# One transformer block: the mixer norm's factor moved behind w_in, with a rearranged passage to the expert gathers

### Which function is being tuned?

```python
def rmsnorm(x, g):
    return x * lax.rsqrt(jnp.mean(x * x, axis=-1, keepdims=True) + EPS) * g

# x (1, 256, 2048), everything float32; w_in (2048, 6168)
h = x
h = h + token_mixers(rmsnorm(h, norm_mix), w_in, ...)     # GLA and mLSTM heads: xn @ w_in, mixers, y @ w_out
h = h + peer_ffn(rmsnorm(h, norm_ffn), w_query, sub_keys, expert_u, expert_v)
gate = jax.nn.sigmoid(rmsnorm(h, norm_ple) @ w_ple_gate)
h = h + gate * (p @ w_ple)
return rmsnorm(h, norm_final)

def peer_ffn(...):                                        # for each block of 128 tokens
    q = (xb @ w_query).reshape(128, 8, 2, 128)            # 8 heads
    sc = jnp.einsum('thpd,hpkd->thpk', q, sub_keys)       # 128 keys a half
    sv, si = lax.top_k(sc, 16)                            # then the best 16 of the 16 x 16 sums
    top_s, idx = ...                                      # 16 experts of 16384 for each token and head
    g = jax.nn.softmax(top_s)
    a = jax.nn.gelu(jnp.einsum('thkd,td->thk', expert_u[idx], xb))
    return jnp.einsum('thk,thkd->td', g * a, expert_v[idx])
```

### What does the change do?

In the first stage raw tokens are transposed, and only the norm's gain is applied to them; the factor of each token is formed later and multiplied to the products of w_in (on VectorE for the first four chunks, on ScalarE in the copies out of the others) and to the small products. The gain alone of the parameters is transposed ahead, the others after slice 0. The first two slices order their products high by high, high by low, low by high. The second norm's squares are taken in two parts, the first head's query is formed for block 0 alone first, ScalarE takes over the scaling of the scores, and five queries instead of six are formed ahead of the gathers' sums. The first two groups of gathers have issue code of their own: twelve U rows, then four V rows of the first group each followed by a U row.

```diff
         PH_NO = {"A": 0, "B": 1, "G": 2}
-        EARLY = 6
+        EARLY = 5
+        AHEAD = 12
...
+    pool.wait_ge(hi_done, 2)
+    pool.wait_ge(lo_done, 1)
+    nc.gpsimd.tensor_tensor(w_lo[:, 1, :, :], raw[:, 1, :, :], w_hi[:, 1, :, :].bitcast(F32),
+                            ALU.subtract).then_inc(lo_done, 1)
     wv = w_in[0].rearrange("(k p) n -> p k n", p=P)
     pool.dma_start(wsm[:, :, 0:RANK], wv[:, :, GLR:GLR + RANK]).then_inc(wsm_in, 16)
     pool.dma_start(wsm[:, :, RANK:NSM], wv[:, :, GATES:GATES + 2 * H]).then_inc(wsm_in, 16)
...
-    for q in range(2):
-        pool.wait_ge(hi_done, q + 1)
-        nc.gpsimd.tensor_tensor(w_lo[:, q, :, :], raw[:, q, :, :], w_hi[:, q, :, :].bitcast(F32),
-                                ALU.subtract).then_inc(lo_done, 1)
...
+    def row_u(g, e, k):
+        pool.wait_ge(u_free, g * TOPK + k + 1)
+        nc.gpsimd.indirect_dma_start(
+            u_ring[:, k % DEEP, :], None, u_rows,
+            bass.IndirectOffsetOnAxis(idxu[:, e, k:k + 1], 0)).then_inc(u_in[k % DEEP], 16)
...
+    def first_group():
+        pool.wait_ge(idx_ready, 1)
+        nc.gpsimd.tensor_copy(idxu[:, 0, :], idxn[:, :]).then_inc(idx_taken, 1)
+        pool.wait_ge(idx_taken, 1)
+        for k in range(AHEAD):
+            if k < DEEP - 1:
+                pool.wait_ge(u_slot_read, k + 1)
+            if k == DEEP - 1:
+                pool.wait_ge(q_ready, 2)
+            row_u(0, 0, k)
+            if k == DEEP - 1:
+                nc.gpsimd.tensor_copy(idxv[:, 1, :], idxu[:, 0, :]).then_inc(idx_moved, 1)
+        pool.wait_ge(idx_moved, 1)
+        pool.wait_ge(q_ready, 4)
+        for k in range(DEEP):
+            row_v(0, 1, k)
+            row_u(0, 0, AHEAD + k)
...
+    def second_group():
+        pool.wait_ge(idx_ready, 2)
+        nc.gpsimd.tensor_copy(idxu[:, 1, :], idxn[:, :]).then_inc(idx_taken, 1)
+        pool.wait_ge(idx_taken, 2)
+        for k in range(TOPK):
+            row_u(1, 1, k)
+            if k >= DEEP:
+                row_v(0, 1, k)
...
-    step(0, 0, True, False)
-    step(1, 1, True, True)
+    first_group()
+    second_group()
...
+        for b in range(NB):
+            ins = act.activation(dst[:, b, :], acc_view(g)[:, b, :], func, scale=stat[:, 16 + b:17 + b])
+        ins.then_inc(acc_free[g % 2], 1)
...
-    act.wait_ge(x_in[0], 16)
-    rms_square(h[:, 0, :], y[:, 0, :], 0, 0)
-    rms_sqrt(1, 0, 2)
+    t_hi_part("A", (0, 1))
     split_hi(0)
-    t_hi_part("A", (0, 1))
...
+        if s == 2:
+            act.wait_ge(wsm_in, 32)
+            act.activation(wsm_hl[:, :, 0:NSM], wsm[:, :, :], ACT.Copy).then_inc(smw_hi, 1)
+        if s in (2, 3):
+            rms_square(h[:, s - 2, :], y[:, s - 2, :], 0, s - 2)
+        if s == 3:
+            rms_sqrt(1, 0, 2)
...
     for s in range(NQ * gB + 2, NQ * gG):
         split_hi(s)
+    act.wait_ge(h_chunk, ND - 1)
+    for b in range(NB):
+        act.drain()
+        act.activation(xn2[:, 0, 0:3 * CW], h[:, b, 0:3 * CW], ACT.Square, accum_out=stat[:, 24 + b:25 + b]).then_inc(ssq_ready, 1)
     act.wait_ge(h_ready, NB)
     for b in range(NB):
         act.drain()
-        rms_square(h[:, b, :], xn2[:, 0, :], 1, b)
+        act.activation(xn2[:, 0, 0:CW], h[:, b, 3 * CW:], ACT.Square, accum_out=stat[:, 2 + b:3 + b]).then_inc(ssq_ready, 1)
     rms_sqrt(2, 2, 4)
+    def take_first_query():
+        act.wait_ge(q_first, 1)
+        act.activation(qt_of(0)[:, :, 0:P], first_q.rearrange("p (a t) -> p a t", t=P), ACT.Copy).then_inc(qt_first, 1)
     def take_query(hh):
...
         act.wait_ge(q_ready, hh + 1)
         if hh >= 2:
             act.wait_ge(score_ready, hh - 1)
-        act.activation(qt_of(hh), q_bank(hh).rearrange("p (a t) -> p a t", t=S), ACT.Copy).then_inc(qt_ready, 1)
+        first = P if hh == 0 else 0
+        act.activation(qt_of(hh)[:, :, first:], q_bank(hh).rearrange("p (a t) -> p a t", t=S)[:, :, first:],
+                       ACT.Copy).then_inc(qt_ready, 1)
+    def take_scores(hh):
+        act.wait_ge(score_ready, hh + 1)
+        for b in range(hh == 0, NB):
+            ins = act.activation(sc[:, b * PH + hh, :], score_bank(hh)[:, b * 2 * NK:(b + 1) * 2 * NK],
+                                 ACT.Copy, scale=stat[:, 18 + b:19 + b])
+        ins.then_inc(score_taken, 1)
...
+    take_scores(0)
+    take_scores(1)
+    for hh in range(2, EARLY):
         take_query(hh)
+        take_scores(hh)
     gelu_of(0)
-    for g in range(1, 1 + PH - EARLY):
+    for g in range(1, 2 + PH - EARLY):
         softmax_top(g)
-        take_query(EARLY + g - 1)
+        if g > 1:
+            take_scores(EARLY + g - 2)
+        if g <= PH - EARLY:
+            take_query(EARLY + g - 1)
         gelu_of(g)
-    with act.Fori(1 + PH - EARLY, G - 2) as g:
+    with act.Fori(2 + PH - EARLY, G - 2) as g:
         softmax_top(g)
         diags(g - 1)
...
-    dve.wait_ge(x_in[1], 16)
-    V.tensor_tensor_reduce(out=y[:, 1, :], in0=h[:, 1, :], in1=h[:, 1, :], scale=1.0, scalar=0.0,
-                           op0=ALU.mult, op1=ALU.add, accum_out=stat[:, 1:2]).then_inc(ssq_ready, 1)
     wait_mix(dve, "par")
-    V.tensor_copy(par[:, :], mix_of("par")[:, 0:NPAR]).then_inc(free_sem("par"), 1)
-    dve.drain()
-    rms_scale(1, 2, 0, 2)
-    for b in range(NB):
-        V.tensor_scalar(diag[:, b, :], ident[:, :], stat[:, 16 + b:17 + b], None, ALU.mult).then_inc(src_ready, 1)
+    V.tensor_copy(par[:, pM:pM + KT], mix_of("par")[:, 0:KT]).then_inc(free_sem("par"), 1)
     t_scale("A", pM, 0)
     t_scale("A", pM, 1)
     t_lo_part("A", 0)
     t_lo_part("A", 1)
+    split_lo(0)
     t_scale("A", pM, 2)
     t_scale("A", pM, 3)
     t_lo_part("A", 2)
     t_lo_part("A", 3)
...
         if i == 0:
-            V.tensor_copy(small_t, m[0:2 * NSM, 0:S]).then_inc(free_sem("sm"), 1)
+            V.tensor_tensor(small_t, m[0:2 * NSM, 0:S], rs_row[0:2 * NSM, :], ALU.mult).then_inc(free_sem("sm"), 1)
...
+    def token_scales():
+        rms_scale(1, 2, 0, 2)
+        for b in range(NB):
+            V.tensor_scalar(diag[:, b, :], ident[:, :], stat[:, 16 + b:17 + b], None, ALU.mult).then_inc(src_ready, 1)
+    def take_columns(g):
+        dst = (gq[:, :, :], gk[:, :, :], cin[:, 0:H, CONV - 1:], cin[:, H:2 * H, CONV - 1:])[g]
+        dve.wait_ge(slice_used, NQ * (g + 1))
+        V.scalar_tensor_tensor(dst, acc[g % 2][:, :].rearrange("p (s t) -> p s t", t=S), KSC if g == 0 else 1.0,
+                               rs_row.unsqueeze(1).to_broadcast([P, H, S]), ALU.mult, ALU.mult).then_inc(acc_free[g % 2], 1)
+        dve.drain()
...
-        if s in (3, 5, 7):
-            small_steps((s - 3) // 2)
+        if s == 2:
+            dve.wait_ge(smw_hi, 1)
+            V.tensor_tensor(wsm_hl[:, :, NSM:2 * NSM], wsm[:, :, :], wsm_hl[:, :, 0:NSM].bitcast(F32), ALU.subtract).then_inc(smw_lo, 1)
+        if s == 3:
+            token_scales()
+        if s == 4:
+            wait_mix(dve, "rsb")
+            V.tensor_copy(rs_row, mix_of("rsb")[:, 0:S]).then_inc(free_sem("rsb"), 1)
+            dve.drain()
+        if s in (4, 5, 7):
+            small_steps({4: 0, 5: 1, 7: 2}[s])
         if s == 4:
             clear_scores_and_make_masks()
+        if s in (5, 9, 13, 17):
+            take_columns(s // 4 - 1)
         if s in (9, 10, 11):
             log_decays(s - 9)
     t_scale("Q", pF, 3)
-    def take_scores(hh):
-        dve.wait_ge(score_ready, hh + 1)
-        for b in range(NB):
...
-    rms_scale(2, 4, 2, 4)
+    dve.wait_ge(ssq_ready, 6)
+    V.tensor_tensor(stat[:, 2:4], stat[:, 2:4], stat[:, 24:26], ALU.add)
+    dve.drain()
+    rms_scale(2, 6, 2, 4)
     dve.wait_ge(nffn_in, 16)
     normed(0)
-    take_scores(0)
+    take_first_scores()
     dve.drain()
     top_k(0)
     dve.drain()
     current_top(0)
-    products(0, 0, range(0, 5))
-    take_scores(1)
-    for k in range(5, 11):
+    products(0, 0, range(0, 2))
+    dve.wait_ge(score_taken, 2)
+    for k in range(2, TOPK):
         products(0, 0, (k,))
-        top_k_stage(1, 2 * (k - 5))
-        top_k_stage(1, 2 * (k - 5) + 1)
-    products(0, 0, range(11, 13))
-    take_scores(2)
-    products(0, 0, range(13, 15))
-    take_scores(3)
-    products(0, 0, range(15, TOPK))
+        if k - 2 < STAGES:
+            top_k_stage(1, k - 2)
     weights(0)
...
         dve.drain().then_inc(src_ready, 1)
-    def one_group(g, b, more=()):
+    def one_group(g, b):
         dve.drain()
         current_top(g)
         products(g, b, select=g + 1)
-        for hh in more:
-            take_scores(hh)
         weights(g)
-    one_group(1, 0, (4, 5))
-    for hh in range(EARLY, PH):
-        one_group(hh - EARLY + 2, 0, (hh,))
+    for g in range(1, PH - EARLY + 2):
+        dve.wait_ge(score_taken, g + 2)
+        one_group(g, 0)
+    dve.wait_ge(score_taken, PH)
     for b in range(NB):
         if b == NB - 1:
...
-            pe.wait_ge(src_ready, {"A": b, "B": NB + kh, "G": 2 * NB + 2 * b + kh}[phase] + 1)
+            if phase == "A":
```

(161 more changed lines are left out.)

32 lines of the change are left out of this document (12 added, 20 removed).

### What did one profiled run look like?

The page is one execution under the profiler, slowest core; times in us unless marked ns, Lnnn a source line. Parts: engine busy times, 40 slices in busy tenths (PEclk is TensorE's granted clock), DMA queues, the critical chain, the costliest instruction groups (busy, mean ns, idle before and its releaser), DMA issues.

```text
span 1887.6 us, 16206 instructions
## 1 busy us (share of the span) xinstructions
PE 1564.6 (83%) x5380; PEld 917.5 (49%) x5383; DVE 1095.0 (58%) x1519; ACT 399.6 (21%) x558; POOL 864.1 (46%) x1149
## 2 busy tenths in 40 slices
PE   7999999999988987777777777777777777878896
PEld 6998888788844542222222222322222223333485
DVE  4667546554955755556565555655556565554664
ACT  4445445331011110101101011011111101111243
POOL 3000000001675756666666767666666765576200
PEclk9999999999999999999999999999999999999998
DMA  7444545856799999999999999999999999999851
GB/s 229 157 157 158 177 147 168 291 199 256 278 404 421 421 419 419 422 421 422 422 422 422 422 421 421 421 422 422 422 422 422 422 422 421 421 420 416 323 201 67
DMA packets 126353, 648.31 MB, mean 343 GB/s; under 512 B 10076, under 2 KB 10184, under 8 KB 59736
## 3 DMA queue, kind: packets, MB, share of 16 engines
q0 software_dynamic: 74688, 541.59, 69.5%
q1 hardware_dynamic: 51408, 105.91, 16.3%
q10 hardware_dynamic: 200, 0.06, 0.0%
HBM read 645.42 MB, written 2.10 MB: 343 GB/s over the span
## 4 chain that ended last, share of the span: by engine, by line
POOL 31%; PE 29%; issue 18%; DMA 15%; DVE 4%; ACT 1%; DVEq 1%; POOLq 0%; ACTq 0%; SPq 0%
PE acc L1414 16%; DMA v_ring<-in_peer_v_dram,idxv 13%; POOL u_ring L477 9%; POOL v_ring L484 9%; POOL tick L483 9%; PE acc L1427 4%; POOL tick L476 3%; PE acc L1657 3%; PE mix L1414 2%; DMA u_ring<-in_peer_u_dram,idxu 2%; PE mix L1657 1%; DVE u_ring L1214 1%; PE acc L1607 1%; PE mix L1470 1%; POOL tick L447 1%
## 5 line engine op out<-in xcount | busy, mean ns | idle before, releaser
L1214 DVE CUSTOM_DVE_ANT_0 u_ring<-u_ring,xn 128x2048 f32<-128x2048 f32 x256 | 586.6, 2292 | 471.7 <-DMA u_ring<-in_peer_u_dram,idxu 470.3
L1657 PE MATMUL mix<-v_ring,diag 128*128 128x512 f32 x1024 | 479.1, 612 | 145.8 <-DMA v_ring<-in_peer_v_dram,idxv 135.3
L1657 PE MATMUL acc<-v_ring,diag 128*128 128x512 f32 x960 | 442.3, 605 | 138.6 <-DMA v_ring<-in_peer_v_dram,idxv 135.3
L1657 PEld LDWEIGHTS mix<-v_ring,diag 128*128 128x128 f32 x1024 | 188.5, 193 | 420.1 <-issue 249.9
L1657 PEld LDWEIGHTS acc<-v_ring,diag 128*128 128x128 f32 x960 | 174.7, 191 | 403.4 <-issue 224.9
L483 POOL TENSOR_TENSOR tick<-tick 128x1 f32<-128x1 f32 x240 | 212.8, 887 | 322.2 <-PE mix L1657 170.4
L477 POOL DMA_INDIRECT u_ring<-in_peer_u_dram,idxu x256 | 260.9, 1019 | 40.6 <-issue 36.0
L709 ACT ACTIVATE diag<-ident,wgt 128x128 f32<-128x128 f32 x240 | 92.3, 398 | 829.5 <-PE mix L1657 448.5
L484 POOL DMA_INDIRECT v_ring<-in_peer_v_dram,idxv x240 | 243.0, 1013 | 37.7 <-issue 7.0
L846 DVE TENSOR_TENSOR w_lo<-raw,w_hi 128x2048 fp32r<-128x2048 f32 x62 | 142.1, 2292 | 148.5 <-ACT w_hi L547 147.6
L547 ACT ACTIVATE w_hi<-raw 128x2048 fp32r<-128x2048 f32 x64 | 122.5, 1914 | 212.7 <-PE acc L1414 146.9
(11 more groups left out here) (299 smaller groups left out, 1449.8 us busy)
## 6 DMA issues: line engine op xcount, KB each, us to landing
raw<-in_w_in_dram SPq DMA_DIRECT2D x48, 1024.0 KB, 5.1
raw<-in_w_out_dram SPq DMA_DIRECT2D x16, 1024.0 KB, 5.3
raw<-in_w_ple_gate_dram SPq DMA_DIRECT2D x16, 1024.0 KB, 5.1
raw<-in_peer_query_dram SPq DMA_DIRECT2D x5, 1024.0 KB, 5.1
qw_u<-in_peer_query_dram SPq DMA_DIRECT2D x4, 1024.0 KB, 14.3
qw_v<-in_peer_query_dram SPq DMA_DIRECT2D x4, 1024.0 KB, 9.7
u_ring<-in_peer_u_dram,idxu POOLq DMA_INDIRECT x256, 16.0
v_ring<-in_peer_v_dram,idxv POOLq DMA_INDIRECT x248, 14.9
```

The lines of the kernel that those rows point to most:

```text
L1214: V.tensor_tensor_reduce(out=u_ring[:, k % DEEP, :], in0=u_ring[:, k % DEEP, :], in1=xn2[:, b, :], scale=1.0, scalar=0.0, op0=ALU.mult, op ...
L1657: ins = T.matmul(pairs[j // 2][:, (j % 2) * CW:(j % 2 + 1) * CW], diag[:, k % DEEP, :], v_ring[:, k % DEEP, j * CW:(j + 1) * CW], start=Fa ...
```

### How fast was the old version?

| | |
|---|---|
| median of 3 runs | 1891.07 us (1890.78 to 1891.27) |
| the profiled execution | 1889.44 us, span 1887.6 us |
| TensorE busy | 1564.6 us (83%) |
| VectorE busy | 1095.0 us (58%) |
| ScalarE busy | 399.6 us (21%) |
| GpSimd busy | 864.1 us (46%) |
| mean DMA rate over the span | 343 GB/s |

### What was predicted before the run?

TensorE was taken to bound the kernel up to about 430 us and the row gathers from 530 us. From 1891 us, 3 us (first stage) and 15 us (earlier gather rows) were subtracted: 1873 us, range 1862 to 1885.

### What happened to the run time?

The edit hardly moved the run time (-0.45%).

| | before | after |
|---|---|---|
| median of 5 runs | 1890.78 us (1886.67 to 1891.27) | 1881.26 us (1880.18 to 1882.99) |
| the profiled execution | 1889.44 us, span 1887.6 us | 1882.99 us, span 1881.2 us |
| GpSimd busy | 864.1 us | 836.7 us |

The ratio of after to before is 0.9955 (95% interval 0.9941 to 0.9969): faster by 9.5 us between the medians. The two profiled executions lie 6.4 us apart; that of the kernel after is the slowest of its five.

What follows compares the result with a forecast made beforehand.

Steps and rivals of the forecast that it cites:

- What bounds it: Whole kernel: TensorE the limit up to about 430 us, the row gathers from 530 us at 421 GB/s.
- a start 6.5 us earlier: First stage: the first w_in product starts near 16.5 us instead of 23.14, the weights' rounding being the last wait.
- 3.5 us of new gaps: First stage: charge for small products waiting for the norm and masks holding back the next weights' low part.
- the net of 3 us: First stage: what remains of the 6.5 us earlier start after the 3.5 us charged against it.
- Indices some 4 us sooner: Passage: half of the first query's columns and early sums of squares bring the first indices forward from 458.57 us.
- the wait for the second head's scores: Passage: gives back most of the indices' 4 us before the sixteenth product.
- Six to eight rows ahead by 518 us: Gathers: early V rows and U rows 8 us sooner put 6 to 8 more 1.05 MB rows out, worth 15 us.
- Chances: Whole kernel: faster 0.91, within 0.2% 0.04, slower 0.05.
- the forecast 18 us: Whole kernel: 3 us from the first stage plus 15 us from the gathers, 1891 to 1873 us.
- The strongest way to the other side: First-stage gaps cost 10 us, early V rows only wait for weights, three queries slow TensorE: 1896 us; slower 0.05.

### Why was the prediction half right?

**Main cause.** The kernel is faster because some 2.4 MB more have been read by 600 us (234 instead of 230 GB/s over that time). From there on the gathers run at 421 GB/s in both kernels, so that this lead is worth 5.7 us; the two profiled executions lie 6.4 us apart, and the medians 9.5 us. What is left between the two differences stays open: other sets of runs of the kernel before had medians of 1888.77 and 1889.58 us instead of 1890.78. The gain comes from the passage to the gathers. With the first stage put back as it was, the kernel took 1881.29 us, against 1888.77 us of before on that chip; with the first stage's part alone it took 1890.08 us there. Which of the passage's parts (the squares taken early, the query in two halves, ScalarE's scaling of the scores, five queries instead of six, the order of the rows) gives how much was not tried for each, but for the order of the rows, below.

**What bounds it: right.** TensorE in the first stage, the DMA rate of the gathers from 530 us on in the kernel before (421 GB/s) and from 560 us on in the kernel after. The bytes moved by 600 us give the spans of all seven kernels within some 2 us. That a microsecond won in the first stage reaches the end in full is not shown: two variants whose fifth chunk of w_in (chunk 4) began 2.6 and 2.9 us sooner than with the whole change took 1881.29 us (the passage's part alone) and 1880.05 us (the small columns' load early).

**First stage, a start 6.5 us earlier: right, even too low.** The first product came at 15.00 us instead of 23.14, 1.6 us sooner than forecast. This part was not foreseen: with the load of w_in's small columns issued early, as before the change, the rounding of the first weights began at 14.35 us instead of 12.96 and the first product ran at 16.40 us, against a forecast of 16.5.

**First stage, 3.5 us of new gaps: the first step that failed.** They cost 9.3 us: 8.1 us were won at the start, and chunk 4 began 1.2 us late. The masks ahead of slice 5's low part (slices are the 1 MB pieces of w_in) had been seen. Two things had not. The load of the small columns moved behind GpSimd's low part of slice 1 and landed at 29.7 us; ScalarE waited 6.69 us for it, and the next slice's rounding stood behind that wait. With this load issued early again the gap at slice 3 was gone. And the slices behind the two waits ran at a mean granted clock of 0.77 and 0.80 instead of 1.00: they took 7.51 and 7.27 us instead of 5.76 and 6.02. Of the 9.3 us, 3.5 are the wait ahead of slice 3, 2.3 the longer wait ahead of slice 5 (2.91 instead of 0.64 us), 3.0 the lower clock, and about 0.5 small products added between the slices. So the net of 3 us was not there: with the first stage's part alone the kernel was 1.3 us slower than before.

**Indices some 4 us sooner: right** (454.62 instead of 458.57 us). That the wait for the second head's scores would give most of it back was wrong: the twelfth U row was still 5.5 us ahead (486.36 instead of 491.89 us). It was given back by the sixteenth product, which started at 520.66 us, before at 515.44, but through the wait and the V rows of the next step. From 430 to 480 us, before any V row was out, 313 GB/s were moved instead of 273, which is 2.0 MB more.

**Six to eight rows ahead by 518 us, worth 15 us: the step that halved the sum.** The lead, counted from 430 us, was 4.9 MB at 520 us (324 against 270 GB/s), which is between four and five rows of 1.05 MB, and 2.7 MB at 560 us (334 against 313). At 2.4 us for a megabyte that is 11.5 us shrinking to 6.5; with the passage's part alone the kernel gained 7.5 us. The V rows went out at 493.31 us, as forecast (495). They were taken for pure gain, though, added to U rows that would also come sooner. In fact the first group's last four U rows were put behind the same wait for the fourth query, for which GpSimd stood 6.01 us, and the DMA engines ran empty from 492 to 496.5 us; then these rows shared the queue with the V rows. So the weights came only 2.5 us sooner (523.25 instead of 525.80 us), and the second group's U rows 3.8 us sooner, not 8. Meanwhile the V ring was full: four rows are all that can be ahead, and GpSimd, which issues in order, held U rows behind the next V row. From 520 to 540 us 326 GB/s were moved where the kernel before moved 393.

Two runs bear on it. With all sixteen U rows ahead of the wait and the four V rows behind them, the thirteenth U row went out at 489.95 instead of 496.47 us, the weights came at 511.95 us, 520 to 540 us moved 410 GB/s, and the kernel took 1876.41 us, 12.4 us under before on its chip, where the whole change was 9.5 us under. With all U rows first and no early V row it took 1880.61 us, 9.0 us under before on its chip and much the same as the whole change: as the change orders them, the early V rows bring no more than the U rows they delay would have brought.

**Chances: right in direction.** The forecast of 1873 us was too low; half of the forecast 18 us arrived. The strongest way to the other side was nearer than its chance: its gaps of 10 us in the first stage were 9.3 us, and the early V rows did wait for the group's weights, the first from its issue at 493.31 us to the sum at 525.27. That the kernel is still faster is due to the rows that went out earlier, 2.0 MB more by 480 us.

How much of the difference that is left belongs to TensorE's three queries among the gathers was not tried by itself.

### What carries over to other kernels?

A row fetched early is a gain only until its ring is full; ask what frees the slots, and put what leads to that first in the queue, ahead of data that merely waits for it. When small loads are moved behind a longer instruction of their issuing engine, look for the engine that takes them in order with the main stream. A start moved forward is spent by every new gap behind it, and here the slice behind a gap of 3.5 us on TensorE lost another 1.75 us to a lower clock.

### What did the runs show of the hardware that was not expected?

GpSimd's issue of a gather took 0.94 us as a rule, but 2.86 and 2.18 us for the first two V rows, which were issued within VectorE's products (493.07 to 495.36 and 496.79 to 499.07 us) and ended some 0.8 us behind them; where issues followed the release by a product's end they took 0.94 us. From start to start the next issue came 3.16 and 2.48 us later instead of 1.24. The page "SBUF — State Buffer" of the Trainium skill (section "SBUF: two separate sides") says that VectorE and GpSimd share a port pair which one of them holds for a whole instruction (on VectorE's side for an operation in a two-port mode or, against a GpSimd operation that reads SBUF, one with two SBUF inputs), and that GpSimd cannot write the descriptors of a transfer while a two-port operation runs. The trace agrees with such a lock, with about 1.2 to 1.9 us for each issue; in which of these modes the product ran, no run here shows.

The clock's mean was 0.77 in the slice behind a wait of 3.54 us and 1.00 in the first slices, which followed a wait of 1.33 us; a first slice behind a wait of 2.7 us, in the run with the small columns' load early, had 0.77 again. The lower of the two levels is 1.2 GHz, the upper 2.4. The page "TensorE: Matmul & The Clock Gate" of the Trainium skill (section "Part 1: The HAM clock gate") says that the half rate is the resting state and activity lifts it; these stretches agree. One stretch of the kernel before (109.0 to 118.3 us, 0.82) fell with no wait ahead of it that the trace shows; in two variants the slice that fills most of it ran at 1.00 (5.95 instead of 7.45 us).
